# A hybrid streaming encoder layer on 8 cores: attention's DMAs issued by SP, the causal mask by a narrower value product, sums of squares on VectorE, scores three units ahead

## The chip, the cores and the metric

One Trainium2 chip, eight cores, one program on each. Every core computes one element of the batch (the prompt of 4096 tokens and the sample of 64 tokens of that element); the cores exchange nothing. The time is that of the slowest core, in microseconds on the device.

## The reference, cut to what matters

One trunk layer, for the prompt (T = 4096, no past) and for the sample (T = 64, 2048 cached positions):

```python
h = rmsnorm(x, norm1_g) * (1 + sc1) + sh1
u, v, c_q, c_kv, k_r = split(h @ w_in)          # widths 512, 512, 384, 256, 32
y_a = gelu(u) * (mask(w_s) @ gelu(v) + b_s)     # in chunks of 128 tokens
q = mla_queries(c_q)                            # 8 heads x (64 + 32), normed, rotary
ckv, krope = rmsnorm(c_kv), rope(rmsnorm(k_r))  # outputs too
k, vv = mla_keys_values(ckv, krope)             # 8 heads, keys 96 wide, values 64 wide
s = einsum(q, k) * SCALE
mask = (k_pos // 64) <= (q_pos // 64)           # causal over chunks of 64
y_b = softmax(where(mask, s, -max)) @ vv
x = x + g1 * (concat(y_a, y_b) @ w_out)
h2 = rmsnorm(x, norm2_g) * (1 + sc2) + sh2
x = x + g2 * ((silu(gate) * up) @ w_ffn_out)    # gate, up = split(h2 @ w_ffn_in), 2816 wide each
```

## The kernel before, in words

The prompt is cut into eight blocks of 512 tokens (blocks 1 to 8, four tiles of 128 rows each); block 0 is the sample (64 rows, 16 cached key tiles plus its own). The blocks run one after the other in one program with five engines whose orders are written out by hand; semaphores tie them. A class `Q` leaves out waits that are already known to hold.

Each block has, in this order: the v projection and gMLP, the latent projections with queries, keys and values (here the FFN-in products of the block before fill TensorE: `fill`, `a_fill`), then the **attention stage**, then the output projection with the residual (L1089 on TensorE, L1660 on VectorE), and the u projection of the next block (L865).

The attention stage is a loop over units u = h * G + gi: head h and key tile gi, with G key tiles a head (4 in block 1, then 8, 12, ... 32; in block 0 three groups). For one unit

- TensorE computes the transposed scores of 128 keys against up to 512 queries into one of the PSUM banks 2 to 5 (`scores`, L1044). It does so NLOOK = 2 units ahead of the value products.
- ScalarE takes the exp into one of four buffers in SBUF (`expo`, L1354) and, before it does, waits that the value product of four units earlier is done.
- TensorE multiplies by the values (L1072). The value tile holds 64 columns of values and 64 of ones, so the same product sums the softmax's denominators. For the last four key tiles of a head, the diagonal ones, query columns start at c0 = 0, 128, 256, 384, and keys 64 to 127 must not count for the first 64 of them: GpSimd writes zeros there in the exp's result (a memset of 64x64, L785), and the value product waits for `g_mz`.
- After a head's last unit VectorE takes the reciprocal (L1643) and scales (L1645). The banks 6 and 7 take turns by head.

Between the units `b_fill(n, u)` places other work by a planner (`b_entries`, `b_places`): a list in order, each entry with a cost, spread evenly over the units by the cost. For block n of the prompt it holds the FFN-out of block n-1 (176 products L896 in four passes of 44; entries `o`, with cost 1; the last one of a tile is followed by VectorE's `out_add`, L1524), the loads of x for block n+1 (`xl`), its sums of squares (`xs`, cost 3: ScalarE's square with an accumulator, L1139, then GpSimd's root, L683 and L686, then VectorE's scaling, L1488), the reload of x for the residual (`xr`), four groups of transposes into banks 0 and 1 with their modulation (`t1`, cost 3, L838 and L1498), and the loads of y for the adds (`xo`). Each engine walks the same list and does its own part. FFN-out of block 0 has two passes of 22, done in block 1.

SP issues the weights only. A ring of four slots of 1 MB (`ring_u`, `ring_v`, `ring_gu`, `ring_o`) brings each piece as soon as TensorE has used the piece four before it; each pass of FFN-out takes four pieces, so each piece waits for its like of the pass before. ScalarE issues all DMAs of the attention stage between its exps: at its start the store of the block's keys (L1186) and four stores of its values (L1188), the loads of x (L1368) and of y (L1203); after the exp of a head's fourth unit (third in block 0) the keys of the next head (L1173) and every second head the values of the next pair (L1180); the stores of y (L1213), which wait for the output adds; the reloads of x (L1232), which wait for the scaling of VectorE. What such an issue waits for, the exps behind it wait for too. Before the stage ScalarE also waits for its own stores of the last latent tiles.

Keys have two buffers in SBUF, by the parity of the head, values two by the parity of the pair. The keys and values of the block itself are in SBUF (KB, VB) already.

## Time and profile before

| what | us |
|---|---|
| time, median of 3 runs | 2852.16 (2847.59 to 2941.95) |
| profiled execution, its own time | 2849.58 |
| span of its slowest core (core 6), which the rows show | 2848.0 |
| spans of the eight cores | 2816.1 to 2848.0 |
| TensorE busy | 2147.4 |
| ScalarE / VectorE / GpSimd busy | 1122.8 / 893.2 / 481.6 |

The span runs from the first to the last instruction of a core. Times in the rows are microseconds from the span's start, where not marked ns. PE is TensorE's products, PEld its weight loads, ACT ScalarE, DVE VectorE, POOL GpSimd, SP SyncE; a q behind it (ACTq) marks an instruction that the engine's sequencer issues. L12 is line 12 of the kernel. Products are pipelined, so the time of a single one contains its way through the array, and busy time is the union of these times.

### The profile page before, as it was taken

To read this page: it belongs to the slowest core of one execution; us is meant where nothing else is said; L and a number is where in the kernel's file an instruction comes from. 1 tells how busy PE (TensorE), PEld (TensorE's weight loads), DVE (VectorE), ACT (ScalarE), POOL (GpSimd) and SP (SyncE) were. 2 spreads that over 40 slices of the span, in tenths; PEclk is the share of its full clock that TensorE was granted. 3 is DMA by queue.
4 is the path that set the end of the run, shared out by engine and by line. 5 is a ranking of instruction groups with operands and counts; after the bars stand their busy time and mean duration, and the time that the engine had idled before them with its cause. 6 is when DMAs were issued, how large, how long until landed. Compare 5 with 4: busy or idle time off the path is not lost.

```text
span 2848.0 us, 36906 instructions; the slowest of 8 cores (2816.1 to 2848.0 us)
## 1 busy us (share of the span) xinstructions
PE 2147.4 (75%) x10991; PEld 1002.9 (35%) x10991; DVE 893.2 (31%) x1181; ACT 1122.8 (39%) x2069; POOL 481.6 (17%) x1013
## 2 busy tenths in 40 slices
PE   6800004356499889889998988898889898999899
PEld 1200002234244335334443443353435344443344
DVE  0115202223534433343334323332333223332221
ACT  0110232322223423443374247435742586258720
POOL 0000003305115104102400320041004100230000
PEclk9855556567799889999999999998999999999999
DMA  7578995454743853674576366536653656355444
GB/s 212 181 235 267 294 276 168 143 169 140 250 143 133 251 196 113 212 236 150 161 222 216 106 198 202 198 114 203 197 203 112 188 189 204 124 169 171 146 133 155
DMA packets 210633, 525.43 MB, mean 184 GB/s; under 512 B 57797, under 2 KB 111621, under 8 KB 202886
## 3 DMA queue, kind: packets, MB, share of 16 engines
q1 hardware_dynamic: 124618, 365.55, 40.5%
q10 hardware_dynamic: 85824, 157.52, 17.7%
q8 instruction: 98, 1.61, 0.2%
q14 instruction: 93, 0.76, 0.1%
HBM read 434.85 MB, written 88.15 MB: 184 GB/s over the span
## 4 chain that ended last, share of the span: by engine, by line
PE 63%; DMA 11%; DVE 6%; POOL 6%; issue 5%; ACT 4%; ACTq 4%; SPq 2%; DVEq 0%; POOLq 0%
PE ps L881 18%; PE ps L896 11%; PE ps L1072 8%; PE ps L1044 8%; PE ps L1089 5%; POOL ST L686 4%; DMA AT<-w_ffn_in 3%; PE ps L811 3%; DVE CH L1643 2%; PE ps L920 2%; PE ps L1026 2%; ACTq L1188 2%; DMA AT<-w_ffn_out 2%; PE ps L865 1%; SPq L491 1%
## 5 line engine op out<-in xcount | busy, mean ns | idle before, releaser
L1354 ACT ACTIVATE CH<-ps 128x512 bf16<-128x512 f32 (+3 forms) x1176 | 628.6, 560 | 289.5 <-PE ps L1044 175.8
L881 PE MATMUL ps<-HF,FR 128*128 128x512 bf16 (+1 forms) x3168 | 660.6, 366 | 18.7 <-DVE UT L1541 8.1
L896 PE MATMUL ps<-FR,AT 128*128 128x512 bf16 (+1 forms) x1452 | 490.0, 396 | 23.0 <-DVE HA L1498 18.6
L881 PEld LDWEIGHTS ps<-HF,FR 128*128 128x128 bf16 x3168 | 292.3, 100 | 347.3 <-issue 41.7
L1072 PE MATMUL ps<-CH,VH 128*128 128x512 bf16 (+1 forms) x1024 | 360.7, 373 | 57.6 <-ACT CH L1354 57.1
L1044 PE MATMUL ps<-QT,KH 96*128 96x512 bf16 (+1 forms) x1024 | 360.2, 377 | 43.5 <-DMA KH<-s_k_s 36.8
L1643 DVE RECIPROCAL CH<-ps 64x512 f32<-64x512 f32 (+1 forms) x72 | 219.2, 3044 | 459.1 <-PE ps L1072 458.3
L1161 ACT ACTIVATE SG<-ps 128x512 f32<-128x512 f32 (+1 forms) x198 | 110.0, 556 | 447.2 <-PE ps L881 439.9
L686 POOL TENSOR_TENSOR ST<-ST,CF 128x1 f32<-128x1 f32 (+5 forms) x181 | 244.4, 1350 | 27.1 <-POOL ST L683 0.4
L1509 DVE TENSOR_TENSOR AT<-ps,SG 128x512 bf16<-128x512 f32 (+1 forms) x198 | 126.4, 638 | 383.4 <-PE ps L881 372.8
L838 PE MATMUL ps<-CB,VG 64*128 64x64 bf16 x8 | 0.9, 225 | 305.3 <-DVE VG L1488 304.4
L683 POOL TENSOR_SCALAR ST<-ST 128x1 f32<-128x1 f32 (+5 forms) x181 | 43.9, 242 | 1080.6 <-ACT VG L1139 435.1
L896 PEld LDWEIGHTS ps<-FR,AT 128*128 128x128 bf16 (+1 forms) x1452 | 145.0, 102 | 198.4 <-issue 58.9
L785 POOL MEMSET CH<- 64x64 bf16 x256 | 38.7, 153 | 858.6 <-ACT CH L1354 854.9
L1072 PEld LDWEIGHTS ps<-CH,VH 128*128 128x128 bf16 x1024 | 97.5, 104 | 193.9 <-issue 105.6
L1044 PEld LDWEIGHTS ps<-QT,KH 96*128 96x128 bf16 x1024 | 96.4, 103 | 146.3 <-issue 60.1
L1072 PE MATMUL ps<-CH,VB 128*128 128x256 bf16 (+4 forms) x264 | 81.7, 311 | 47.6 <-POOL CH L785 44.6
L1089 PE MATMUL ps<-WC,UT 128*128 128x512 bf16 (+1 forms) x264 | 76.9, 418 | 45.3 <-DVE YB L1645 45.3
L838 PEld LDWEIGHTS ps<-CB,VG 64*128 64x128 bf16 x8 | 0.5, 107 | 307.1 <-issue 307.1
L1524 DVE TENSOR_TENSOR XO<-ps,XO 128x512 f32<-128x512 f32 (+1 forms) x66 | 45.5, 690 | 200.8 <-PE ps L896 200.7
L1026 PE MATMUL ps<-WC,HA 128*128 128x288 bf16 (+3 forms) x528 | 85.8, 318 | 0.0
L1128 ACT ACTIVATE CH<-FR 128x2816 bf16<-128x2816 f32 x8 | 20.0, 2541 | 158.6 <-DMA FR<-w_ffn_in 158.6
(153 smaller groups left out, 2116.9 us busy)
## 6 DMA issues: line engine op xcount, KB each, us to landing
FR<-s_ffn_in SPq DMA_DIRECT2D x99, 1024.0 KB, 5.2
FR<-s_ffn_out SPq DMA_DIRECT2D x64, 768.0 KB, 4.8
FR<-s_ffn_out SPq DMA_DIRECT2D x64, 640.0 KB, 5.1
CH<-x_p ACTq DMA_DIRECT2D x48, 512.0 KB, 5.9
WC<-s_wout SPq DMA_DIRECT2D x9, 2048.0 KB, 9.3
FR<-w_ada SPq DMA_DIRECT2D x11, 1536.0 KB, 8.7
XO<-y_p ACTq DMA_DIRECT2D x64, 256.0 KB, 5.7
y_p<-XO ACTq DMA_DIRECT2D x64, 256.0 KB, 4.3
```

The lines of the kernel that those rows point to most:

```text
L686: e.tensor_tensor(out=ST(0, rows, o, (1, w)), in0=ST(0, rows, o, (1, w)), in1=CF(0, rows, C_MH, (1, w)), op=ALU.pow).then_inc(sem, 1)
L811: ins = e.matmul(PS[cb](0, 2, 0, (1, 512)), lhsT=CF(0, 128, C_SC + kc * 2, (1, 2)), rhs=t_(0, 128, o_ + cb * 512, (1, 512)), start=(kc == ...
L881: ins = e.matmul(PS[b](0, 128, 0, (1, B.NQ)), lhsT=FR(0, 128, base + (j % 2) * 2048 + kc * 256 + part * 128, (1, 128)), rhs=HF(0, 128, kc ...
L896: ins = e.matmul(PS[b](0, B.rows, 0, (1, 512)), lhsT=AT(0, 128, j * TB + tts[i] * B.rows, (1, B.rows)), rhs=FR(0, 128, base + (j - OCH[c][ ...
L1026: ins = e.matmul(PS[b](0, rows, 0, (1, w)), lhsT=HA(0, 128, kc * TB + s * rows, (1, rows)), rhs=WC(0, 128, wo + kc * w, (1, w)), start=(kc ...
L1044: ins = e.matmul(PS[b](0, rk, s_ * NQ + c0, (1, NQ - c0)), lhsT=keys(B, h, kt, rk), rhs=QT(0, 96, h * TB + c0, (1, NQ - c0)), start=True, ...
L1072: ins = e.matmul(PS[b](0, 128, c0, (1, NQ - c0)), lhsT=values(B, h, kt, rk), rhs=CHb(0, rk, pb + s_ * NQ + c0, (1, NQ - c0)), start=(gi == ...
L1089: ins = e.matmul(PS[b](0, rows, 0, (1, 512)), lhsT=src(0, 128, (g % 4) * TB + t * rows, (1, rows)), rhs=WC(0, 128, g * 1024 + half * 512, ...
L1161: e.activation(out=SG(0, 128, (j % 2) * 512, (1, B.NQ)), in_=PS[b](0, 128, 0, (1, B.NQ)), func=AF.Silu).then_inc(FREE[b], 1)
L1354: e.activation(out=CHb(0, rk, B_PT + ((B.u0 + u) % 4) * 512 + c0, (1, ncol)), in_=PS[b](0, rk, c0, (1, ncol)), func=AF.Exp, scale=SCALE).t ...
L1509: e.tensor_tensor(out=AT(0, 128, j * TB, (1, B.NQ)), in0=PS[b](0, 128, 0, (1, B.NQ)), in1=SG(0, 128, (j % 2) * 512, (1, B.NQ)), op=ALU.mul ...
L1643: e.reciprocal(out=rc, in_=PS[b](64 - y0, 64, 0, (1, NQ))).then_inc(S["v_rec"], 1)
```

## The change

- `b_entries` has new entries `xn` (VectorE's scaling of a tile), apart from `xs` (its sum of squares), with no cost for either; sums of tiles 0 and 1 stand before the last piece of pass 0 and those of tiles 2 and 3 inside pass 2; the transposes come before pass 3 as before. In block 0, which has no FFN-out, everything without cost falls into unit 0.
- The sum of squares is taken by VectorE in two instructions, a product of x with itself into SG and a reduction; GpSimd's root divides by D with its first instruction.
- GpSimd's memsets and the semaphore `g_mz` are gone. A diagonal value product is split: all 128 keys for the columns from c0 + 64 on, then 64 keys for the columns c0 to c0 + 63.
- NLOOK is 3.
- All DMAs of the attention stage are issued by SP, from a list `b_transfers` in order of units, in which the ring's pieces of FFN-out stand as well. SP carries out one entry after the other and waits for each one's own condition; but for ring pieces it waits for the first exp of the block. The keys of the next head stand at unit h * G + 1. The ring's loads of u and v for the next block, which stood directly behind the pieces of FFN-out, now come after the last stores of y.
- ScalarE issues nothing in the stage any more, and no longer waits for the latent stores; its issues of the other stages, those of block 0's cache and of the last FFN-out stay.

```diff
-NLOOK = 2
+NLOOK = 3
@@ def b_entries(n):
+    sums = [[("xs", t, 0), ("xs", t + 1, 0)] if nx else [] for t in (0, 2)]
+    norm = [[("xn", t, 0), ("xn", t + 1, 0)] if nx else [] for t in (0, 2)]
+    late = [("xr", t, 0) for t in range(min(2, BL[n].NT))] + [("t1", i, 0) for i in range(4) if nx]
     out = [("xl", 0, 0), ("xl", 1, 0)] if nx else []
-    out += o[0] + last[0] if o else []
-    out += [("xs", 0, 0), ("xs", 1, 0)] if nx else []
-    out += o[1] if o else []
+    if not o:
+        return out + sums[0] + norm[0] + [("xl", 2, 0), ("xl", 3, 0)] + sums[1] + norm[1] + late
+    out += o[0] + sums[0] + last[0] + norm[0] + o[1][:6]
     out += [("xl", 2, 0), ("xl", 3, 0)] if nx else []
-    out += last[1] if o else []
-    out += o[2] + last[2] if len(o) > 2 else []
-    out += [("xs", 2, 0), ("xs", 3, 0)] if nx else []
-    out += [("xr", t, 0) for t in range(min(2, BL[n].NT))]
-    out += [("t1", i, 0) for i in range(4)] if nx else []
-    out += o[3] + last[3] if len(o) > 3 else []
+    out += o[1][6:] + last[1]
+    if len(o) == 2:
+        return out + sums[1] + norm[1] + late
+    out += o[2][:18] + sums[1] + o[2][18:] + norm[1] + last[2] + late + o[3] + last[3]
     return out
-    cost = [{"o": 1, "t1": 3, "xs": 3}.get(e[0], 0) for e in E]
+    cost = [{"o": 1, "t1": 3}.get(e[0], 0) for e in E]
@@
+def b_transfers(n):
+    B, at = BL[n], {}
+    for u in range(B.NU):
+        for kind, a, z in BE[n][u]:
+            at[kind, a] = u
+            if kind == "o":
+                at["o", a, z[0]] = u
+    out = [(1, "kv", 0)] if n and n + 1 < NBLK else []
+    for p in range(len(BL[n - 1].passes) if n else 0):
+        out += [(at["o", p - 1, c] + 1 if p else 0, "ring", (p, c)) for c in range(4)]
+        out += [(at["xo", p], "xo", p)]
+        out += [(at["o", p] + 3, "yo", p)] if p + 1 < len(BL[n - 1].passes) else []
+    for t in range(4 if n + 1 < NBLK else 0):
+        out.append((at["xl", t], "xl", t))
+    for t in range(min(2, B.NT)):
+        out.append((at["xr", t] + 4, "xr", t))
+    for h in range(8):
+        if B.past and h < 7 or n + 1 < NBLK and BL[n + 1].past and n + 1 > 1 and h == 7:
+            out.append((h * B.G + 1, "k", h + 1))
+            if h in (0, 2, 4, 7):
+                out.append((h * B.G + 2, "v", h // 2 + 1))
+    return sorted(out, key=lambda x: x[0])
@@ sp_program, in the attention stage of block n
+            for k in range(max(0, NT - 2), NT):
+                q.wait_ge(S["st_c%d" % (k % 2)], 16 * tile_count(n, k))
+                q.wait_ge(S["st_r%d" % (k % 2)], 16 * tile_count(n, k))
+            for u, kind, a in b_transfers(n):
+                if kind == "ring":
+                    ring_o(n - 1, a[0], a[1])
+                    continue
+                sf, vf = after(("s", n, 0))
+                q.wait_ge(sf, vf)
...
+                elif kind == "k":
+                    if a == 8:
+                        q.wait_ge(S["st_k"], 64 + 16 * n)
+                        q.wait_ge(S["st_vb"], 256 + 64 * n)
+                    sf, vf = after(("s", n, (a - 1) * B.G))
+                    q.wait_ge(sf, vf)
+                    load_keys(e, q, n + a // 8, a % 8)
+                else:
+                    q.wait_ge(S["p_pv"], B.u0 + (2 * a - 2) * B.G)
+                    load_values(e, q, n + a // 4, a % 4)
             if n:
-                for p in range(len(BL[n - 1].passes)):
-                    for c in range(4):
-                        ring_o(n - 1, p, c)
+                store_y(e, q, n - 1, len(BL[n - 1].passes) - 1)
+            if n + 1 < NBLK:
+                ring_u(n + 1)
+                ring_v(n + 1)
+            for k in range(2, NT):
+                load_xr(e, q, n, k)
@@ pe_program, value product of a unit
+                pb = B_PT + ((B.u0 + u) % 4) * 512
                 if not B.s and gi >= G - 4:
-                    q.wait_ge(S["g_mz"], B.m0 + 4 * h + gi - (G - 4) + 1)
-                pb = B_PT + ((B.u0 + u) % 4) * 512
+                    kt, rk, c0 = grp[0]
+                    e.matmul(PS[b](0, 128, c0 + 64, (1, NQ - c0 - 64)), lhsT=values(B, h, kt, 128),
+                             rhs=CHb(0, 128, pb + c0 + 64, (1, NQ - c0 - 64)), start=(gi == 0), stop=False)
+                    grp = [(kt, 64, c0)]
@@ dve_program
+        def sum_in(n, t):
+            B = BL[n]
+            x_, x0, k = xe_buf(n, t)
+            x, sq = x_(0, B.rows, x0, (1, D)), SG(0, B.rows, 0, (1, D))
+            q.wait_ge(LDX[k], XL["xe", n, t][1])
+            q.wait_ge(S["v_sq1"], 2 * (B.c4 + t))
+            e.tensor_tensor(out=sq, in0=x, in1=x, op=ALU.mult).then_inc(S["v_sq1"], 1)
+            q.wait_ge(S["v_sq1"], 2 * (B.c4 + t) + 1)
+            e.tensor_reduce(out=ST(0, B.rows, 160 + t, (1, 1)), in_=sq, axis=AX.X, op=ALU.add).then_inc(S["v_sq1"], 1)
```

## Rows read from the trace of the kernel before

**Rows 1.** Attention stages: window, length, busy PE PEld DVE ACT POOL, PEclk, DMA, GB/s.

```profile
719.50:776.00 56.50, 30.91 (x144) 10.43 (x141) 31.66 (x24) 18.67 (x42) 8.28 (x40) 0.76 0.77 249
924.20:1018.00 93.80, 75.23 (x338) 33.90 (x335) 40.59 (x34) 37.51 (x73) 8.30 (x40) 0.85 0.75 223
1162.80:1267.70 104.90, 87.78 (x402) 39.01 (x399) 40.68 (x34) 56.20 (x105) 8.23 (x40) 0.89 0.73 218
1412.40:1526.80 114.40, 97.72 (x465) 43.68 (x463) 40.70 (x35) 74.16 (x137) 7.82 (x40) 0.94 0.72 221
1671.50:1799.90 128.40, 111.80 (x529) 49.49 (x527) 40.95 (x35) 91.79 (x169) 7.74 (x40) 0.95 0.68 212
1944.50:2089.10 144.60, 127.18 (x594) 55.58 (x591) 40.84 (x35) 110.47 (x201) 8.24 (x40) 0.94 0.65 201
2234.30:2391.90 157.60, 142.38 (x657) 61.37 (x655) 41.25 (x35) 126.79 (x233) 8.55 (x40) 0.95 0.62 194
2535.40:2699.30 163.90, 152.37 (x689) 66.25 (x687) 34.51 (x23) 139.35 (x257) 4.67 (x32) 0.97 0.53 161
```

**Rows 2.** Timeline of ScalarE, block 8.

```profile
2540.16 3.23 ACT L1354 ACTIVATE CH<-ps 128x512 bf16<-128x512 f32 x6 [0.86 <-PE ps L1072]
```

**Rows 3.** What TensorE waited for, whole span: us in total, times, longest.

```profile
PE ps L1072 <- ACT CH L1354: 57.1, 33, 5.2
PE ps L1089 <- DVE YB L1645: 45.3, 9, 9.4
PE ps L1072 <- POOL CH L785: 44.6, 27, 9.2
...
PE ps L1044 <- DMA KH<-s_k_s: 36.8, 7, 15.1
...
PE ps L896 <- DVE HA L1498: 18.6, 6, 4.1
...
PE ps L1044 <- DMA KH<-s_k_p: 5.8, 2, 3.7
```

**Rows 4.** The same for block 1, 719.5 to 776.

```profile
PE ps L1072 <- POOL CH L785: 21.1, 6, 9.2
```

**Rows 5.** Timeline of ScalarE, start of block 3: start us, us, what, idle before.

```profile
1161.98 4.43 ACTq L1188 DMA_DIRECT2D s_v_p<-VB  x4
1166.77 1.28 ACT L1354 ACT_TABLE_LOAD   x1 [4.70 <-issue]
1166.88 2.28 ACTq L1368 DMA_DIRECT2D CH<-x_p  x2
...
1169.19 2.00 ACTq L1203 DMA_DIRECT2D XO<-y_p  x2
...
1171.64 0.33 ACTq L1173 DMA_DIRECT2D KH<-s_k_p  x1
```

**Rows 6.** Timeline of TensorE, ahead of block 1's stage and about block 3's start.

```profile
711.81 0.69 PE L881 MATMUL ps<-HF,FR 128*128 128x64 bf16 x15
...
1155.98 7.07 PE L881 MATMUL ps<-HF,FR 128*128 128x512 bf16 x32
...
1168.81 0.59 PE L1072 MATMUL ps<-CH,VH 128*128 128x512 bf16 x1 [3.83 <-ACT CH L1354]
```

**Rows 7.** Groups by line and form: busy us, mean ns of one, idle before.

```profile
L1643 DVE RECIPROCAL CH<-ps 64x512 f32<-64x512 f32 x64 | 214.7, 3355 | 431.6 <-PE ps L1072 430.8
L1072 PEld LDWEIGHTS ps<-CH,VH 128*128 128x128 bf16 x1024 | 97.5, 104 | 193.9 <-issue 105.6
L1645 DVE TENSOR_TENSOR YB<-ps,CH 64x512 bf16<-64x512 f32 x64 | 44.1, 688 | 6.7
L1591 DVE TENSOR_REDUCE ST<-CH 128x8 f32<-128x512 f32 x32 | 21.7, 678 | 4.2 <-ACT CH L1293 4.2
L1475 DVE TENSOR_TENSOR CH<-FR,WC 128x1024 bf16<-128x1024 f32 x8 | 9.4, 1221 | 1.0 <-DMA FR<-w_out 0.9
```

**Rows 8.** Loads of keys issued between 1160 and 1185 us.

```profile
DMA to landing us min/median/max: 5.3/6.4/7.5
```

More of the change, by code:

```diff
@@ new lines, in store_kv @@
+    def store_kv(e, q, dst, F, kt0, count):
+        q.wait_ge(S["st_k"], 16 * count)
+        q.wait_ge(S["st_vb"], 64 * count)
+        e.dma_start(out=s_k[dst].d(kt0 * 128, (F, 96), (96 * F, 8), (1, 512)), in_=KB(0, 96, 0, (512, 8), (1, 512))).then_inc(S["st_k"], 16)
+        for p in range(4):
+            e.dma_start(out=s_v[dst].d(p * F // 128 * 192 * 128 + kt0 * 192, (F // 128 * 192, 128), (192, 4), (1, 192)),
+                        in_=VB(0, 128, p * 192, (768, 4), (1, 192))).then_inc(S["st_vb"], 16)
@@ new lines, in out_rows, with load_x1 @@
+    def out_rows(m):
+        return y_s if BL[m].s else y_p
+    def load_x1(e, q, m, p):
+        B = BL[m]
+        half, tts, _ = B.passes[p]
+        for i, tt in enumerate(tts):
+            o = oc_index(m, p, i)
+            k = o % 4
+            q.wait_ge(STX[tt], x1_count(m, tt))
+            q.wait_ge(STY[k], y_count(o - 4) if o >= 4 else 0)
+            e.dma_start(out=XO(0, B.rows, k * 512, (1, 512)),
+                        in_=out_rows(m).d((B.t0 + tt * B.rows) * D + half * 512, (D, B.rows), (1, 512))).then_inc(LDO[k], 16)
@@ new lines, in store_y, with load_xr @@
+    def store_y(e, q, m, p):
+        B = BL[m]
+        half, tts, _ = B.passes[p]
+        for i, tt in enumerate(tts):
+            k = oc_index(m, p, i) % 4
+            sf, vf = after(("o", m, p, i))
+            q.wait_ge(sf, vf)
+            e.dma_start(out=out_rows(m).d((B.t0 + tt * B.rows) * D + half * 512, (D, B.rows), (1, 512)),
+                        in_=XO(0, B.rows, k * 512, (1, 512))).then_inc(STY[k], 16)
+    def load_xr(e, q, n, t):
+        B = BL[n]
+        x_, x0 = XC[t]
+        if t < 2 and n + 1 < NBLK:
+            q.wait_ge(S["v_xn1"], BL[n + 1].c4 + t + 3)
+        elif t < 2:
+            q.wait_ge(S["v_xn2"], B.c4)
+            q.wait_ge(STX[t], x1_count(n - 1, t))
+        else:
+            last = oc_index(n - 1, len(BL[n - 1].passes) - 1, len(BL[n - 1].passes[-1][1]) - 1)
+            for o in range(last - 3, last + 1):
+                if o >= 0:
+                    q.wait_ge(STY[o % 4], y_count(o))
+            q.wait_ge(STX[t], x1_count(n - 1, t))
+        src = x_s if B.s else x_p
+        e.dma_start(out=x_(0, B.rows, x0, (1, D)), in_=src.d((B.t0 + t * B.rows) * D, (D, B.rows), (1, D))).then_inc(LDX[t], 16)
@@ L1234, in act_program @@
-        sum_in(0, 0)
         stage_u(0)
@@ L1336, in act_program @@
             G = B.G
-            if not B.s and n + 1 < NBLK:
-                sf, vf = after(("kT", n, NT - 1))
-                q.wait_ge(sf, vf)
-                sf, vf = after(("vv", n, NT - 1))
-                q.wait_ge(sf, vf)
-                store_kv(0, SEQ, B.past, 4 + n - 1)
-            for t in range(max(0, NT - 2), NT):
-                q.wait_ge(S["st_c%d" % (t % 2)], 16 * tile_count(n, t))
-                q.wait_ge(S["st_r%d" % (t % 2)], 16 * tile_count(n, t))
             def expo(u):
```

193 lines of the change are left out of this document (60 added, 133 removed).

## The prediction

> **What bounds the kernel now.** I read the busy time by stage first [rows 1], with a look at how densely exps can follow each other [rows 2]; then what TensorE waited for [rows 3, 4], then the timelines around the start of an attention stage [rows 5, 6], and last the durations of what is moved [rows 7, 8].
>
> Block n has a stage of attention; rows 1 give those of blocks 1 to 8 in order. In blocks 2 to 8 TensorE is busy 75.2 of 93.8 us up to 152.4 of 163.9: 907.6 us of stages hold 113 us of idle TensorE. The reader is to see that nothing else comes near the length of a stage: ScalarE has 139 of 164 at most, VectorE 41. Exps overlap: six take 3.23 us, 0.54 each [rows 2], against 0.58 for a step of TensorE in block 8. So TensorE bounds these stages, and its waits count nearly one for one. Block 1 differs: 30.9 busy of 56.5, VectorE 31.7, and after it 9.4 more for the last reciprocal. Block 0 waits for keys.
>
> By releaser [rows 3] the waits are: exps 57.1 us, the last reciprocal 45.3, POOL's mask 44.6 (21.1 of it in block 1 [rows 4]), keys from HBM 36.8 in block 0 and 5.8 later, and the modulation of the next block 18.6. Rows 5 and 6 show the largest kind: ScalarE issues four value stores for 4.43 us, then loads its table, exps once, issues two loads of y for 2.00 us; meanwhile the first value product waits 3.83 us.
>
> The granted clock is 0.76 in block 1 and 0.85 to 0.97 later [rows 1]. What that costs: a product of 512 columns takes 0.217 us at 2.4 GHz (32 of them in 7.07 us, less the last one's tail [rows 6]). Block 3 has 8 heads of twice 8 full key tiles and four diagonal ones (1280 columns, 0.54 us), 176 FFN products and 32 transposes (1.9 us in all): 16 x (1.74 + 0.54) + 38.2 + 1.9 = 76.6 us. It was busy 87.8. The same sum for blocks 2 to 8 leaves 64 us of work done at 1.2 GHz instead of 2.4, 0.57 us for each us of idle (64/113).
>
> **The change part by part**, against the span of 2848.0 us.
>
> *Waits that go.* Without the memset, and with ScalarE free of DMA issues, sums of squares and a step further ahead, a value product waits for an exp only at the start of a stage. Outside block 1: 57.1 + 44.6 - 21.1 = 80.6 us, taken as 80. Left at each start is score, table load 1.28, exp some 0.6: the first value product comes some 2.7 us after the first score, 1.0 us of it covered by nothing; for seven blocks +7. Block 8, which stores no keys, already starts like that.
>
> *Narrower value products.* 256 diagonal products become two each (w-64 columns, then 64 columns on 64 rows). The columns are the same. 15 products of 64 columns take 0.69 us [rows 6], 0.045 each where 64 columns of a wide one cost 0.027: 256 x 0.025 = +6.5. No row has a change between 128 and 64 rows at this pace. The columns being the same and an instruction more, it can't be below nothing; above, a weight load that nothing hides is 0.10 us [rows 7], so 0 to +26. I take the 64-column row, the nearest.
>
> *Sums of squares.* ScalarE loses its square of a tile. VectorE gets [rows 7] a product of 1024 elements, 1.22 us, and a reduction, twice the 0.68 us of 512 elements less a fixed part, 1.2; 2.5 us with the hop, 10 a block. In blocks 4 to 7 that lies in VectorE's 74 to 116 idle us [rows 1]. In block 2 the first two sums (5 us, right behind a reciprocal) hold the FFN bank at the end of pass 0 for some 2 us, in block 3 one: +3. If all 33 tiles lay bare it would be +82; below nothing it can't be. The four tile normalisations move ahead of the fourth pass, so the reciprocal at three quarters of the stage falls before the last transposed chunk, whose bank is wanted 6 FFN products later than now: of the 18.6 us I keep 8 (block 2: 6, block 3: 1.5), -10.5. The first tile of all costs 1.2 us more, half hidden by the rotary table's load: +0.7.
>
> *DMAs to SP.* They now stand in one line, each waiting at its place. At the start of blocks 2 to 7 this line is: first exp (2.7 us), two loads of y (2.0), two of x (2.3), the key store and four value stores (0.4 + 4.43) [rows 5]; only then head 1's keys, at 11.8 us. Keys issued there land in 5.3 to 7.5 us [rows 8]; I take the lower, as less is still in flight by then: 17 us. Now they are issued at 8.8 us (1171.64 against a stage from 1162.8). TensorE wants them at unit G - 3, with G the key tiles (8, 12, ... 28): at 2.7 + (G - 3) x step, the step being 0.434 + 0.217 x 188/8G, so 1.07 us in block 2 and 0.61 in block 7. That is 8.1, 10.4, 12.5, 14.3, 16.1 and 17.9 us. The first value waits removed above thus come back as waits for keys: 9 + 7 + 4.5 + 3 + 1 + 0 = +24.5. Bounds: landing at 12 us gives +6, at 25 us +67. This is the stall that is next in line. In block 2, with 8.5 us a head, SP also stands behind the ring's slots and the y stores; its key waits go from 5.8 to some 8: +2. The last y stores are now ahead of the ring's next loads, so the x loads behind them come no later.
>
> A rule speaks against this part. Keys of 192 KB issued on ScalarE land in 5.3 to 7.5 us while SP's weights are on their way [rows 8]. The Trainium skill (DMA: Bandwidth & Descriptors, Queues, rings and completion order) says that each DMA engine takes turns between the rows of queues that have work, and that SP and ACT have one row each. By that, keys lose their own turn and stand behind whole weight loads, the first rival below; the same page (Issuing engines are not separate DMA queues) has it that several issuers save only issue time, by which the sum stands.
>
> *Block 1* becomes VectorE's: 8 x (3.36 + 0.69 + 0.1) = 33.2 [rows 7], sums 10, normalisations 3, modulation 4.3, adds 1.4: 52, behind 5 us for the first head and 2 for bubbles: 59 us to the output projection, where it is 56.5 + 9.4 = 65.9 now. -6.5 (bounds -13, where sums hide, and +5, where the last two tiles stall TensorE for their whole 7.5 us).
>
> *Block 0*: keys are asked for after a head's first exp and not its third, two exps of some 0.6 to 0.9 us over the later heads, -8; but all eight tile steps are now placed in unit 0, so TensorE stands at the first transposes till two rounds of loads are through. -4, bounds -10 and +8.
>
> *Clock.* Idle in blocks 2 to 8 was 113 us; left are 7 + 24.5 + 8 + 8 + 3 and some 3 at transposes, 54. At 0.57 each the loss falls from 64 to 31: -33. Bounds: nothing comes back (0), or all (-64).
>
> *Sum*: -80 - 10.5 - 33 + 7 + 24.5 + 2 + 6.5 + 3 + 0.7 - 6.5 - 4 = -90. Span 2758. The profiled execution's own time was 1.6 us above its span and 2.6 below the median of the runs: 2762 us. The 45 us of last reciprocals, the preamble and the projection and FFN-in stages between are untouched.
>
> **Rivals.**
> *Keys late.* Standing behind 640 to 768 KB of weights costs a key load some 3 us more at the 218 GB/s of block 3 [rows 1]. Stages start at 20 us instead of 17 (6 x 3) and the 12 head changes of blocks 2 and 3 lose 1.5 each: +36, with the clock +57, so 2819 us. For it: block 2 already waits. Against: later heads have 10 us or more.
> *VectorE becomes the bound in blocks 2 to 5 as well.* The 10 us a block lie bare there: +40 less the 3 counted, with the clock +58, so 2820 us. For it: reciprocals sit in line ahead of the bank's release. Against: VectorE is busy 41 of 94 us at most.
> *The clock doesn't follow.* Its losses stay at 64: 2795 us. For it: block 7 idles 10% of its time against block 4's 15% and has 0.95 against 0.94. Against: block 8, with the least idle share, has 0.97.
> *Slower: SP is held up.* A wait in SP's line for an output add behind a reciprocal, or for a tile's normalisation, holds the next head's keys, in each of the 49 head changes of blocks 2 to 8. Its price is 1.57 us for each us of wait. From 90/(49 x 1.57) = 1.2 us a change it eats the gain; at 3 us a change it is +231 on the forecast, 2993 us. Against: from block 4 on a head takes 12 to 19 us and such a wait 4 to 5.
>
> **How the numbers follow.** Forecast 0.70, late keys 0.11, VectorE 0.05, clock 0.10, SP held up 0.04. The bounds (keys -18 to +42, clock -31 to +33, narrow products -6 to +20, blocks 0 and 1 -13 to +23) seldom meet: 2712 to 2824 leaves out 2 in 10. A measurement tells about 2%, 57 us, from no change: faster means below 2795. That is the forecast, its upper tail excepted, and half of the clock's case and a part of the others: 0.80; within 2%: 0.15; slower: 0.05.
>
> **What would show it.** Right: no wait of a value product but at starts; blocks 5 to 8 some 14 to 21 us shorter each, block 3 nine, block 2 no shorter; a wait of scores for keys of 4 to 9 us once in blocks 2 to 4, at unit G - 3; block 1 bound by VectorE without a gap; clock 0.97 or more from block 5 on. Wrong: waits for keys at more than one head of blocks 4 to 8, FFN products waiting for output adds, or a clock as before with idle gone.

## The result

Over 13 runs each on one chip, the changed kernel takes 2822.27 us (median) where the kernel before takes 2848.36; the ratio is 0.9915, with a 95% interval from 0.9895 to 0.9934. The change gains 0.85%, some 24 us, where 90 were forecast. The sign is right, but the gain that was forecast is more than three times too large. The time lies within 2% of no change, an outcome to which the prediction gave 0.15 where faster had 0.80, and it is inside the range by 2 us at the slow end (2824).

The profile after (own time 2836.86 us) shows core 0 as the slowest; the rows before were of core 6. The spans of its cores after, those of cores 3 and 4 being next to the middle:

```profile
core 0: 2835.3 us, clock 0.859
...
core 3: 2808.9 us, clock 0.863
core 4: 2809.7 us, clock 0.870
...
core 6: 2808.9 us, clock 0.868
...
```

The middle of the eight (the mean of the fourth and fifth) is 2809.3 us, where it was 2827.5 in the profile before; core 6 went from 2848.0 to 2808.9. So core 6 itself makes the change look larger than it is, as it was the slowest before and not after. I compare core 6 with core 6 below, since the forecast's terms are of its rows, and judge every version by its ratio. In some runs the cores of one die have a lower clock; the medians below contain such runs, the ratios and their intervals don't.

The attention stages of blocks 1 to 8 on core 6 after, columns as in [rows 1]; each window again ends with the last value product:

```profile
710.30:774.00 63.70, 52.98 (x176) 17.20 (x173) 43.53 (x33) 15.08 (x34) 5.40 (x8) 0.50 0.58 167
921.30:1020.30 99.00, 76.11 (x362) 32.66 (x367) 49.70 (x43) 33.81 (x65) 5.04 (x8) 0.90 0.67 199
1165.10:1271.00 105.90, 89.36 (x425) 38.70 (x431) 49.70 (x42) 52.84 (x97) 5.04 (x8) 0.92 0.68 202
1416.70:1526.40 109.70, 100.05 (x487) 44.20 (x495) 49.86 (x43) 71.51 (x129) 5.04 (x8) 0.95 0.72 211
1672.10:1791.60 119.50, 112.81 (x550) 50.28 (x559) 49.99 (x42) 90.22 (x161) 5.04 (x8) 0.97 0.68 206
1936.00:2071.00 135.00, 127.91 (x613) 56.95 (x623) 50.49 (x43) 108.73 (x193) 5.04 (x8) 0.96 0.63 195
2215.60:2360.60 145.00, 139.96 (x676) 62.96 (x687) 50.45 (x43) 124.15 (x225) 5.04 (x8) 0.99 0.61 192
2505.80:2658.50 152.70, 150.75 (x707) 67.27 (x719) 34.16 (x23) 139.59 (x257) 0.00 (x0) 1.00 0.50 153
```

Read the first two numbers after the window. In blocks 2 to 8 the stages add up to 866.8 us (907.6 in [rows 1]), TensorE's busy time to 796.9 (794.5). Idle time fell from 113 to 70 us as it should. The busy time didn't fall, although the clock rose in every one of these stages and is 1.00 in block 8. The same products at a higher clock take less; something was added that the busy time contains. That is the question of this case.

What TensorE of core 6 waited for, after, as in [rows 3]:

```profile
...
PE ps L1174 <- DMA KH<-s_k_p: 46.7, 9, 11.7
PE ps L1222 <- DVE YB L1666: 42.5, 9, 7.1
...
PE ps L1174 <- DMA KH<-s_k_s: 34.6, 7, 20.2
...
PE ps L968 <- DVE CH L1506: 14.0, 2, 10.2
...
PE ps L1026 <- DVE HA L1516: 5.6, 4, 2.6
PE ps L1206 <- ACT CH L1401: 5.2, 7, 0.9
```

The 57.1 us of exps and 44.6 of masks have become 5.2 here and 0.5 at the first product of a pair (L1201); HA went from 18.6 to 5.6; the keys of the past went from 5.8 to 46.7; the transposes of the next block's tiles (L968, L838 before) went from 6.0 to 14.0.

The added busy time stands in the timeline of TensorE (core 6, block 8, after), at the end of a head:

```profile
2562.11 0.35 PE L1201 MATMUL ps<-CH,VB 128*128 128x448 bf16 x1
2562.39 0.20 PE L1206 MATMUL ps<-CH,VB 64*128 64x64 bf16 x1
2562.53 0.39 PE L1174 MATMUL ps<-QT,KH 96*128 96x512 bf16 x1
```

Products overlap, so read from start to start. From the 448 columns to the 64 it is 0.28 us, and from the 64 columns to the next score 0.14, 0.42 for the pair. A single product of 512 columns has 0.217 [rows 6]. The weight loads are of this size (same core, block 8, groups by form):

```profile
L1201 PEld LDWEIGHTS ps<-CH,VB 128*128 128x128 bf16 x32 | 3.2, 98 | 2.7
...
L1206 PEld LDWEIGHTS ps<-CH,VB 64*128 64x128 bf16 x32 | 3.0, 92 | 8.7 <-issue 8.7
```

Both steps are longer than their columns need by about one such load. The start of the load says the same. The load of 64 rows starts only with its own product, not with the product of 448 columns ahead of it:

```profile
2562.39 0.09 PEld L1206 LDWEIGHTS ps<-CH,VB 64*128 64x128 bf16 x1 [0.24 <-issue]
```

Against one product a pair costs 0.20 us more, so 256 of them at this pace are 51 us, where the forecast had 6.5.

The trace of the kernel before already had such a step, at half the clock: in block 0 a head ends with a value product of 64 rows behind eight scores of 96 rows and 64 columns each (core 6, before).

```profile
604.86 0.61 PE L1044 MATMUL ps<-QT,KH 96*128 96x64 bf16 x8
605.40 0.23 PE L1072 MATMUL ps<-CH,VB 64*128 64x64 bf16 x1
605.56 0.26 PE L1044 MATMUL ps<-QT,KB 96*64 96x64 bf16 x1
```

Eight such scores take 0.43 us from start to start (604.43 to 604.86 for the eight value products ahead of them), here it is 0.54; and the 64 columns of the short product, 0.05 us at this pace, take 0.16. That is 0.11 us more on either side. Weights of 64 columns do it too: in block 1 of the kernel before, at 2.4 GHz, two FFN products on weights of 128 rows and 64 columns (at 741.20 on core 6) start 0.16 us behind a score of 128 columns, which needs 0.05, and take 0.55 us for 1024 columns, which need 0.43.

### The profile page after: what moved, and what is told of

Its sections match the earlier page's. It is cut to its first block, busy times and chain, and to the rows that moved or that the text cites. A ratio compares the mean times of both kernels' runs of the same rounds, so it can differ in the third digit from the quotient of the medians.

```text
span 2835.3 us, 36629 instructions; the slowest of 8 cores (2797.0 to 2835.3 us)
## 1 busy us (share of the span) xinstructions
PE 2191.1 (77%) x11053; PEld 1020.8 (36%) x11247; DVE 970.7 (34%) x1247; ACT 1100.2 (39%) x2003; POOL 447.3 (16%) x757
## 4 chain that ended last, share of the span: by engine, by line
PE 65%; DMA 12%; DVE 7%; issue 4%; SPq 4%; POOL 3%; ACT 3%; ACTq 1%; DVEq 0%; POOLq 0%; another core or an unknown queue 0%
PE ps L1011 21%; PE ps L1026 9%; PE ps L1174 8%; PE ps L1206 7%; PE ps L1222 5%; DMA AT<-w_ffn_in 3%; PE ps L941 3%; DMA KH<-s_k_p 2%; PE ps L1156 2%; POOL ST L825 2%; DVE CH L1664 2%; PE ps L1050 2%; DMA AT<-w_ffn_out 2%; SPq L589 2%; PE ps L995 2%
## 5 line engine op out<-in xcount | busy, mean ns | idle before, releaser
L1401 ACT ACTIVATE CH<-ps 128x512 bf16<-128x512 f32 (+3 forms) x1176 | 637.5, 560 | 318.9 <-PE ps L1174 287.2
L1011 PE MATMUL ps<-HF,FR 128*128 128x512 bf16 (+1 forms) x3083 | 663.9, 370 | 25.6 <-DVE UT L1560 10.4
L1026 PE MATMUL ps<-FR,AT 128*128 128x512 bf16 (+1 forms) x1400 | 482.6, 399 | 12.8 <-DVE HA L1516 5.6
L822 POOL TENSOR_SCALAR ST<-ST 128x1 f32<-128x1 f32 (+5 forms) x181 | 52.2, 288 | 1946.1 <-DVE ST L1499 987.3
L1206 PE MATMUL ps<-CH,VH 128*128 128x512 bf16 (+1 forms) x998 | 343.8, 366 | 7.0 <-ACT CH L1401 5.2
L968 PE MATMUL ps<-CB,VG 64*128 64x64 bf16 x8 | 0.9, 225 | 307.9 <-DVE VG L1506 307.0
L968 PEld LDWEIGHTS ps<-CB,VG 64*128 64x128 bf16 x8 | 0.5, 107 | 309.7 <-issue 309.7
L1174 PE MATMUL ps<-QT,KB 96*128 96x256 bf16 (+4 forms) x264 | 84.0, 320 | 0.5
L1201 PE MATMUL ps<-CH,VB 128*128 128x448 bf16 (+3 forms) x256 | 76.3, 298 | 1.3 <-ACT CH L1401 0.5
```

The source lines that it names most:

```text
L1011: ins = e.matmul(PS[b](0, 128, 0, (1, B.NQ)), lhsT=FR(0, 128, base + (j % 2) * 2048 + kc * 256 + part * 128, (1, 128)), rhs=HF(0, 128, kc ...
L1026: ins = e.matmul(PS[b](0, B.rows, 0, (1, 512)), lhsT=AT(0, 128, j * TB + tts[i] * B.rows, (1, B.rows)), rhs=FR(0, 128, base + (j - OCH[c][ ...
L1174: ins = e.matmul(PS[b](0, rk, s_ * NQ + c0, (1, NQ - c0)), lhsT=keys(B, h, kt, rk), rhs=QT(0, 96, h * TB + c0, (1, NQ - c0)), start=True, ...
L1206: ins = e.matmul(PS[b](0, 128, c0, (1, w)), lhsT=values(B, h, kt, rk), rhs=CHb(0, rk, pb + s_ * NQ + c0, (1, w)), start=(gi == 0 and s_ == ...
L1401: e.activation(out=CHb(0, rk, B_PT + ((B.u0 + u) % 4) * 512 + c0, (1, ncol)), in_=PS[b](0, rk, c0, (1, ncol)), func=AF.Exp, scale=SCALE).t ...
```

## The experiments

The runs stand in the order in which they tell the story. "The same chip" means one set of runs that shares those of the kernel before.

### What the narrower value product costs

Three kernels on the changed one, which differ in the second product (and its start flag). The first two leave the mask out, the third leaves it out for keys 64 to 95.

```diff
 a_two_of_128
-                    grp = [(kt, 64, c0)]
+                    grp = [(kt, 128, c0)]
 p_rows_96
-                    grp = [(kt, 64, c0)]
+                    grp = [(kt, 96, c0)]
 a_one_product
-                if not B.s and gi >= G - 4:
...
-                    grp = [(kt, 64, c0)]
...
+                    ins = e.matmul(PS[b](0, 128, c0, (1, NQ - c0)), lhsT=values(B, h, kt, rk),
```

> The changed kernel, but the second, 64-column product of a diagonal unit takes all 128 keys and not the first 64; this leaves out the mask, so the result differs there. Theory A (height): what costs is the change between products of 128 rows and of 64 rows, whose weight loads lie bare on both sides (in the changed kernel a pair takes some 0.20 us more than the single product did, about 50 us over 256 pairs). Then the pair falls to the price of the wide part plus some 0.045 us, and the kernel to 2775 to 2790 us. Theory B (short product): any product of 64 columns is too short to hide the 128-row weight load behind it (about 0.10 us); then half of the price stays and the kernel is at 2795 to 2805 us. Theory C (the pair isn't the cost; blocks 0 and 1 and late keys are): within 8 us of the changed kernel's 2822 us.

> The changed kernel with one value product of full width and 128 rows in a diagonal unit, and no mask at all; the mask is left out of the computation. It gives the price of the whole narrowing, and the floor for any other way to mask. Theory A and B alike: 256 pairs at 0.20 us are gone, some of the clock comes back with block 1 (fewer instructions per unit), 2765 to 2780 us. Theory C: 2810 us or more, since by the forecast's own figure the narrowing was worth 6.5 us.

> The changed kernel with 96 rows of keys in the second product of a diagonal unit in place of 64; the mask of rows 64 to 95 is left out of the computation. It asks which change of rows costs: scores have 96 rows and values 128, and these follow each other at full pace in every kernel. My theory: 96 rows behave as 128, the weight load is hidden again, and the kernel is at 2770 to 2785 us with some 190 and 60 ns for a pair of 448 and 64 columns. Rival: any load of fewer rows than the product before it lies bare, or any second product on other weights of the same unit does; then it is at 2810 to 2830 us like the changed kernel.

Measured: two products of 128 rows 2774.0 us, ratio 0.9732 (0.9618 to 0.9846); one product 2771.19, 0.9725 (0.9668 to 0.9782); 96 rows 2773.9, 0.9761 (0.9735 to 0.9787). Theory A holds and the other two fall: with 128 or 96 rows in the second product nearly the whole price is gone. The timelines at the same place, two of 128 rows first, then 96 rows:

```profile
2501.95 0.35 PE L1201 MATMUL ps<-CH,VB 128*128 128x448 bf16 x1
2502.14 0.19 PE L1206 MATMUL ps<-CH,VB 128*128 128x64 bf16 x1
2502.17 0.38 PE L1174 MATMUL ps<-QT,KH 96*128 96x512 bf16 x1
```

```profile
2504.00 0.35 PE L1201 MATMUL ps<-CH,VB 128*128 128x448 bf16 x1
2504.19 0.19 PE L1206 MATMUL ps<-CH,VB 96*128 96x64 bf16 x1
2504.22 0.38 PE L1174 MATMUL ps<-QT,KH 96*128 96x512 bf16 x1
```

The load of the 96 rows starts with the product ahead of its own:

```profile
2504.00 0.10 PEld L1206 LDWEIGHTS ps<-CH,VB 96*128 96x128 bf16 x1
```

Here the steps are 0.19 and 0.03 us: 0.22 for the pair, as much as the single product. The weight load behind a product of 64 columns is hidden as long as both use 96 or 128 rows. Next to a product of 64 rows it isn't, on either side.

The Trainium skill (TensorE: Matmul & The Clock Gate, The mechanism) says that a weight load is pulled ahead of running products when it goes to other rows of the array or to the background buffer, and in its list that it overlaps only when the rows differ. The trace agrees with the first as far as 96 and 128 rows go, not with the second: these share rows, and the load of the 96 rows at 2504.00 runs beside the product of 128 rows that starts then. Why 64 rows are an exception no run here shows.

The other way round, the pair on the kernel before:

```diff
 b_narrow (on the kernel before; the memsets of GpSimd go)
-                    q.wait_ge(S["g_mz"], B.m0 + 4 * h + gi - (G - 4) + 1)
+                    e.matmul(PS[b](0, 128, c0 + 64, (1, NQ - c0 - 64)), lhsT=values(B, h, kt, 128),
...
+                    grp = [(kt, 64, c0)]
```

> The kernel before with the two narrower value products in place of the memset, and nothing else. Theory A: the memset's waits go (44.6 us) and the pairs cost 45 to 50 us: 2840 to 2860 us, no gain. Theory C, with the sizes of the forecast: 44.6 us of waits gone, 6.5 back, some 20 of the clock returned: 2785 to 2795 us.

Measured: 2879.32 us, ratio 1.0109 (1.0077 to 1.0142). Slower than before, and slower than the 2860 us of my own theory. The reason is in the waits for the exp on core 6:

```profile
PE ps L1069 <- ACT CH L1350: 57.0, 33, 5.0
...
PE ps L1064 <- ACT CH L1350: 15.9, 13, 6.1
```

L1064 is the first product of a pair, L1069 every other value product; 73 us in all. So of the 102 us for exps and masks in [rows 3] only 29 went, and the pairs cost some 50. Of the 44.6 us put down to the mask, 15.9 are waits for a late exp that come back under their own name; the other 29 needed both, a late exp and the memset behind it, or are hidden by the longer pairs, which these rows don't separate.

### What the move of the DMAs and the lead are worth

```diff
 d_sp_alone (the changed kernel less three parts)
-NLOOK = 3
+NLOOK = 2
...
+                    q.wait_ge(S["g_mz"], B.m0 + 4 * h + gi - (G - 4) + 1)
...
+            e.activation(out=j_(0, B.rows, j0, (1, D)), in_=x_(0, B.rows, x0, (1, D)), func=AF.Square, scale=D ** -0.5,
+                         accum_out=ST(0, B.rows, 160 + t, (1, 1))).then_inc(S["v_sq1"], 2)
 m_sums_act: the same with NLOOK = 3
 b_look3: the kernel before with NLOOK = 3
```

In `d_sp_alone` the new order and cost of the tile steps (`b_entries`) and the earlier place of the keys stay with the move; no run has the move without them.

> The kernel before with the attention's DMAs moved to SP and the order of the tile steps as changed, and nothing else: memset mask, sums on ScalarE, scores two units ahead. Theory of the forecast: the waits for exps (51 to 57 us) were ScalarE's DMA issues, so they nearly all go and come back in part as 40 to 50 us of waits for keys; the mask's waits of 39 to 45 us stay. 2815 to 2840 us: the move alone gains little, and it gains with the lead of three, which alone gained nothing either. Rival: the waits for exps come from the lead of two; then under a third of them goes and, with late keys on top, the kernel is slower than before, 2860 us or more.

> The kernel with DMAs on SP alone (2762 us), and scores three units ahead in place of two; memset mask and sums on ScalarE as before. It is at the same time the changed kernel without its pairs and without its sums on VectorE. My theory: once ScalarE issues no DMAs, a lead of two leaves some 16 us of waits for exps, most of them at starts, so the lead of three is worth 0 to 10 us: 2750 to 2765 us. That gives the gain of the whole change to the move of the DMAs, and makes the 30 us of mask waits of the kernel with memset and sums on VectorE (2796 us) the work of the sums, for whose result GpSimd waits in line ahead of its memsets. Rival: those mask waits belong to the lead of three; then 2785 us or more.

> The kernel before with scores three units ahead of the value products and nothing else. Its waits for exps (57 us) come from DMA issues on ScalarE of 2 to 6 us at a time, which a unit more of lead (0.4 to 1 us) covers in small part; its waits for the mask (45 us) are of single steps and are covered more. My theory: 25 to 40 us of waits go, 2800 to 2825 us with the clock. Rival: the unit of lead alone does what the whole change was to do with the waits (80 us and the clock): under 2780 us.

Measured: the move with the new order of tile steps 2761.74 us, ratio 0.9712 (0.9693 to 0.9730); with the lead of three 2757.78, 0.9717 (0.9689 to 0.9745); the lead alone 2858.89, 0.9975 (0.9926 to 1.0025). Both of my figures for the first and the third were wrong. The move with its order gains 82 us, not 10 to 35, and the lead of three gains nothing that these intervals show, with it or without (alone it could be 21 us at most). The waits of `d_sp_alone`, core 6:

```profile
PE ps L1184 <- DMA KH<-s_k_p: 35.1, 9, 8.7
...
PE ps L1212 <- ACT CH L1418: 15.6, 17, 1.5
...
PE ps L1212 <- POOL CH L925: 2.1, 4, 0.6
PE ps L1184 <- POOL CH L925: 1.6, 1, 1.6
```

The memsets are still there, yet their 44.6 us of waits are 3.7, and the 57.1 for exps are 15.6. Most exps had waited behind ScalarE's DMA issues, and memsets behind such exps. But not all was the issues: the second longest mask wait of the kernel before, in block 1, stood behind ScalarE's square of a tile of x that hadn't landed (core 6):

```profile
763.11 1.06 ACT L1139 ACTIVATE CH<-CH 128x1024 bf16<-128x1024 f32 x1 [7.18 <-DMA CH<-x_p]
765.77 0.59 PE L1072 MATMUL ps<-CH,VB 128*128 128x512 bf16 x1 [7.70 <-POOL CH L785]
```

That wait, and the 12 us by which those for HA fell (18.6 to 6.9), may as well be owed to the order of the tile steps. With the lead of three the waits for exps fall to 9.3 us and those for the past keys rise to 50.3: scores run ahead, so keys are wanted a unit earlier.

### The sums of squares

```diff
 a_sums_act (on the changed kernel), x_sums_act (on a_exp_bias, below)
-                    elif kind == "xs":
-                        sum_in(n + 1, a)
...
+            e.activation(out=j_(0, B.rows, j0, (1, D)), in_=x_(0, B.rows, x0, (1, D)), func=AF.Square, scale=D ** -0.5,
...
+                for kind, a, z in b_fill(n, u):
+                    if kind == "xs":
+                        sum_in(n + 1, a)
 a_memset (on the changed kernel): one product, and
+                    e.memset(CHb(64, 64, B_PT + ((B.u0 + u) % 4) * 512 + (gi - (G - 4)) * 128, (1, 64)), 0.0).then_inc(S["g_mz"], 1)
```

> The changed kernel with the sums of squares of the input tiles back on ScalarE and nothing else undone. In the kernel whose mask is a bias of the exp the same edit gave 17 us, most of it in block 1 (62.5 to 54.1 us) and block 0. My theory: the pairs don't bear on it, 2800 to 2812 us, 10 to 22 us faster than the changed kernel. Rival: block 1 is held by its pairs and their low clock as much, and nothing is gained until these go: 2817 us or more.

> The kernel with the mask by a bias of the exp, and the sums of squares of the input tiles back on ScalarE (one instruction a tile instead of a product and a reduction on VectorE); everything else is left. The forecast's figures for the move were: 5 us in blocks 0, 2 and 3, nothing from block 4 on, and in block 1 up to 10 us of VectorE's line, now seen as a stall of 10 us at the first transposes. By those it is 5 to 15 us faster than the same kernel with the sums on VectorE. Rival: the sums were no cost anywhere, and ScalarE, which now has two exps per diagonal unit and 1.2 us more per tile, makes the value products wait: 0 to 10 us slower.

> The changed kernel with the mask of before: one value product per diagonal unit, behind a memset of 64 x 64 probabilities on GpSimd; everything else (DMAs on SP, sums on VectorE, scores three units ahead) as changed. Theory A: with a unit more of lead the memset is done before its product wants it, so of the 44.6 us of mask waits under 10 come back and the kernel is at 2770 to 2790 us, faster than the changed kernel by 30 to 50. Rival: the memset's chain (exp, hop, GpSimd behind its roots, hop) is longer than the lead in the short blocks, the waits of block 1 (21 us) stay whole and the later ones by half; then 2800 to 2815 us.

Measured: sums back on ScalarE in the changed kernel 2808.64 us, 0.9885 (0.9870 to 0.9900), which against 0.9915 is 9 us; the intervals touch, and both were measured on different chips. With the mask by a bias it is 2757.63 against 2774.44 on one chip, 0.9674 (0.9640 to 0.9708) against 0.9729 (0.9694 to 0.9764): 16 us. The memset with sums on VectorE: 2795.58, 0.9806 (0.9750 to 0.9862), which lies between the figures of the theory and of its rival, and against m_sums_act, from which it differs in the sums alone but which ran on another chip, 25 us. The waits of block 1 in a_memset (core 6) show two of the paths:

```profile
PE ps L978 <- DVE CH L1513: 11.6, 1, 11.6
...
PE ps L1212 <- POOL CH L925: 8.4, 1, 8.4
```

L978 is the first transpose, which waits for the tiles' normalisation behind the sums. L1212 is a value product whose memset stands on GpSimd behind the root of a sum that VectorE hasn't taken yet. In m_sums_act the waits for L925 are 1.7 us over the whole span, and 31.4 in a_memset. So the rival for a_memset was right that mask waits stay, for a reason that neither theory had.

### Another mask

```diff
 a_exp_bias (on the changed kernel; one value product again)
...
+                if not B.s and u % G >= G - 4:
+                    ins = e.activation(out=CHb(0, 128, B_PT + ((B.u0 + u) % 4) * 512 + c0, (1, 64)), in_=PS[b](0, 128, c0, (1, 64)), func=AF.Exp,
+                                       scale=SCALE, bias=CF(0, 128, C_MH + 20, (1, 1)))
+                    c0, ncol = c0 + 64, ncol - 64
```

> The whole computation, with the mask made by ScalarE: in a diagonal unit the exp of the first 64 columns is an instruction of its own whose bias is -500 for keys 64 to 127, so their probabilities are zero; the value product is again one of 128 rows, and neither memset nor pair is left. My theory: it costs 256 short exps on an engine that is not the bound, and no wait of TensorE; 2770 to 2785 us, as the kernel with one product and no mask (2771), and faster than the memset with three units of lead (2796), whose mask waits are 30 us on core 0. Rival: the second exp lengthens the chain from score to value product by some 0.3 us where units are short (blocks 1 and 2 and the ends of heads), and waits for exps come back: 2790 to 2810 us.

Measured: 2774.44 us, 0.9729 (0.9694 to 0.9764), the time of the kernel without any mask. The column C_MH + 20 holds 0 for partitions 0 to 63 and -500 for the others. 256 short exps more on ScalarE cost nothing that these runs can tell.

### The place of the keys in SP's line

The timeline of SP's issues, changed kernel, core 6, start of block 3 (the stage begins at 1165.1):

```profile
1167.72 0.81 SPq L550 DMA_DIRECT2D XO<-y_p  x2
1168.62 0.85 SPq L589 DMA_DIRECT2D CH<-x_p  x2
1169.63 0.34 SPq L533 DMA_DIRECT2D s_k_p<-KB  x1
1170.02 7.19 SPq L535 DMA_DIRECT2D s_v_p<-VB  x4
1177.25 1.08 SPq L520 DMA_DIRECT2D KH<-s_k_p  x1
...
1188.48 0.32 SPq L589 DMA_DIRECT2D FR<-s_ffn_out  x1
1188.89 0.38 SPq L520 DMA_DIRECT2D KH<-s_k_p  x1
```

The first keys are issued 12.2 us into the stage (the last two lines are of the next head, for later). The score that wants them starts at:

```profile
1183.42 0.58 PE L1174 MATMUL ps<-QT,KH 96*128 96x512 bf16 x1 [8.70 <-DMA KH<-s_k_p]
```

That is 18.3 us into the stage. In blocks 2 to 7 these waits are 11.65, 8.70, 6.74, 4.62, 5.11 and 2.99 us, 39.8 in all, each at the third unit from the end of the first head.

```diff
 x_keys_first (on a_exp_bias)
-            out.append((h * B.G + 1, "k", h + 1))
+            out.append((h * B.G + 0.5 if h else -1, "k", h + 1))
...
-                out.append((h * B.G + 2, "v", h // 2 + 1))
+                out.append((h * B.G + 2 if h else -0.5, "v", h // 2 + 1))
 s_keys_early (on x_sums_act; keys and values of head 1 behind the four ring loads)
-            out.append((h * B.G + 1, "k", h + 1))
+            out.append((h * B.G + 1 if h else 0, "k", h + 1))
...
-                out.append((h * B.G + 2, "v", h // 2 + 1))
+                out.append((h * B.G + 2 if h else 0, "v", h // 2 + 1))
-    return sorted(out, key=lambda x: x[0])
+    return sorted(out, key=lambda x: (x[0], x[1] != "ring" and x[1:] not in (("k", 1), ("v", 1)), x[1] != "ring"))
 s_look2: s_keys_early with NLOOK = 2
 d_keys_early: the order of s_keys_early in d_sp_alone
```

> The kernel with the mask by a bias of the exp, and SP's line reordered: the keys and values of head 1 stand ahead of everything else of the stage, and those of the later heads ahead of the other transfers of their unit. My theory, that keys are late because they stand in SP's line behind y and x loads and the key store: of 46 us of waits for keys in blocks 1 to 8 some 10 are left (block 2 wants them 8 us into the stage), of 33 to 37 us in block 0 some 12 less, and with the clock it is 30 to 50 us faster than the same kernel without the reordering. Rival, that keys are late because the queue and its engines are full of weights: waits shrink by under 15 us and the time by under 10.

> The kernel with the mask by a bias of the exp and the sums on ScalarE (2758 us), and in SP's line the keys and values of head 1 right behind the four loads of FFN weights of unit 0, ahead of the y and x loads and the key store; the other heads' loads stay where they are. In the reordering that lost 41 us these four weight loads had come to stand behind the keys' wait for the first exp, and TensorE waited 79 us for them. My theory, that the keys of head 1 are late by their place in the line: of the 52 us of waits for keys in blocks 1 to 8 under 20 are left, of 31 us in block 0 under 20, none for FFN weights appear, and with the clock it is 25 to 50 us faster: 2710 to 2735 us. Rival, that the four weight loads of 1 MB each, issued just before, hold the engines, so keys land late wherever they stand in the line: waits fall by under 15 us, 2745 us or more.

> The kernel with keys early, sums on ScalarE and the mask by a bias of the exp (2735 us), with scores two units ahead in place of three. Theory: with the DMAs off ScalarE a lead of two is nearly enough; but the two exps of a diagonal unit follow each other, so some waits at the ends of heads come back: 2735 to 2750 us. Rival: the lead of three is what keeps the waits for exps away, and 30 to 50 us return: 2765 us or more.

> The kernel with DMAs on SP alone (memset mask, sums on ScalarE, lead of two; 2762 us), and the keys and values of head 1 right behind the four loads of FFN weights of unit 0. The reordering gave 23 us to the kernel with the mask by a bias. My theory: the same here, waits for keys in blocks 1 to 8 from 35 to under 25 us and 2735 to 2745 us; then the best version needs one part of the change only, with its line of DMAs in another order. Rival: with the shorter lead the keys are wanted a unit later, so less is won: 2750 us or more.

Measured: x_keys_first 2815.9 us, 0.9885 (0.9855 to 0.9915), 44 us slower than its base (0.9729). Its waits on core 6:

```profile
PE ps L1030 <- DMA FR<-s_ffn_out: 79.7, 8, 12.1
PE ps L1178 <- DMA KH<-s_k_s: 20.9, 6, 5.3
PE ps L1178 <- DMA KH<-s_k_p: 17.1, 6, 5.6
```

The waits for keys fell as expected. But an entry that waits for the first exp now stood ahead of the four loads of FFN weights, which until then had waited for nothing, and TensorE waited 79.7 us for these. It is the rival "SP is held up" of the prediction, made by hand.

With the keys behind these four loads s_keys_early has 2734.82 us, 0.9611 (0.9592 to 0.9630), 18 us less than its base by the ratios (0.9674), and 25 to 50 were expected: 29.3 us of waits for the keys of the past are left, not under 20. Head 1's keys no longer make anyone wait, but head 2's do, since the four value stores behind them hold SP for 9.76 us:

```profile
1149.01 0.32 SPq L520 DMA_DIRECT2D KH<-s_k_p  x1
1149.42 0.38 SPq L527 DMA_DIRECT2D VH<-s_v_p  x1
...
1152.59 9.76 SPq L535 DMA_DIRECT2D s_v_p<-VB  x4
...
1164.05 0.38 SPq L520 DMA_DIRECT2D KH<-s_k_p  x1
```

The lead of two makes no difference here either: 2733.49 us, 0.9619 (0.9603 to 0.9635). And the kernel with the DMAs on SP, the new order of tile steps and the keys early, and no other part of the change, reaches 0.9632 (0.9613 to 0.9651), with 2735.6 us for the slowest span of its profiled run. These three are the best versions; they can't be told apart.

## Why the prediction was wrong

By its own terms, on core 6 where not said otherwise:

- *Waits that go, -80 us.* Right: 101.7 us of waits for exps and masks [rows 3] became 5.7, and in blocks 2 to 8 they are one of 0.5 to 0.9 us a stage, as foretold. That part of the mask waits was late exps was not seen, but the two had been summed.
- *Narrower value products, +6.5 us.* This is the step that failed: it measured 51 us (256 x 0.20), and m_sums_act against a_sums_act (0.9717 and 0.9885) gives 48 of the whole time. The forecast took the step of 64-column products that all have 128 rows, "the nearest", and its own sentence that no row shows a change between 128 and 64 rows at this pace was the warning; block 0 of the same trace shows the change at 1.2 GHz, with 0.11 us on each side. Its upper bound was one bare load per pair, +26; there are two, one on each side of the short product. An operation that no row had been read for was bounded too narrowly. It shows in every block: each of blocks 5 to 8 got 9 to 13 us shorter and not 14 to 21, and 32 pairs are 6.4 us a block.
- *Sums of squares, +3 us, and block 1, -6.5 us.* The +3 was right where it was placed: at the end of pass 0 TensorE waits for an output add behind the sums 2.80 us in block 2 and 0.74 in block 3, and not at all with the sums on ScalarE. Mis-sized was the rest, above all block 1: the sums cost 9 to 16 us in all. Block 1 was to be 59 us long and VectorE's without a gap. It is 70.8 to the output projection (65.9 before), and VectorE is busy for 50.0 of it. TensorE spends its attention stage at 1.2 GHz (0.50 in the row above, 0.76 in [rows 1]) and is busy for 53.0 of 63.7 us, where it was for 30.9 of 56.5; and it stands 10.20 us for the tiles of the next block, behind sums and normalisations. With sums on ScalarE, still with pairs (a_sums_act), that stall is 4.1 us and the stretch to the output projection 58.1. With neither pairs nor such sums (x_sums_act) the stage is 54.1 us, at a clock of 0.75.
- *Keys late, +24.5 us and 2 more.* The right mechanism, in the right unit of each block, too small: 39.8 us at the starts, and 6.9 at other heads where 8 were expected. The four value stores held SP for 7.19 us where they had held ScalarE for 4.43 [rows 5], and the keys landed in some 6 us and not in 5.3: 18.3 us into block 3's stage for 17; in blocks 6 and 7 it is over 20.
- *Modulation, -10.5 us.* 18.6 became 5.6, -13: right.
- *Block 0, -4 us.* 60.4 became 60.0 (first score to last value product): inside its bounds. TensorE waits 20.2 us once for head 1's keys, behind four loads of x, and less at each later head.
- *Clock, -33 us.* Right mechanism, and somewhat more. Blocks 2 to 8 were busy 794.5 us with 64 of loss; take the 45 us of their 224 pairs from 796.9 and 752 are left, 21 more than the 731 that the full clock would give, so 43 us of the loss came back for 43 us less of idle. From block 5 on it is 0.97, 0.96, 0.99 and 1.00, where 0.97 or more was foretold.
- *The sum.* For blocks 2 to 8 the parts of the forecast give some -81 us, and they measured -41. The pairs are 39 of the 40 that are missing; late keys (+15) and the clock and the modulation (-10, -2.5) nearly cancel. Block 1 took 11 us more than foretold, and block 0 four. In all core 6 is 39 us shorter. The rest lies between the cores: core 6 was 20 us above the middle of the eight in the profile before, and in the profile after it is at the middle.

Of the rivals, none came true as such. That two of them have the measured time (late keys 2819, VectorE 2820) is chance: neither had the pairs. Late keys were a part of it (15 of the 36 us that rival had), far more by the line than by the queue. The keys issued at 1188.89, 0.41 us behind 768 KB of weights, landed in 4.5 us; all 55 loads of past keys on core 6 land in 3.4 to 10.1 us, 5.9 in the median, where it was 2.4 to 10.4 and 5.3 before. The rule of the Trainium skill (DMA: Bandwidth & Descriptors, Queues, rings and completion order) by which they would lose their turn of their own and stand behind the weights isn't borne out by these rows, beyond the 0.6 us of the median. The sums on VectorE make TensorE wait above all in blocks 0 and 1, and for 3.5 us in blocks 2 and 3.

What stays open: why the array treats 64 rows otherwise than 96; what the move of the DMAs and the order of the tile steps are worth each; and the price of the sums in the changed kernel itself, 9 us with intervals that touch, 16 and 25 in its relatives.

## What to carry to other kernels

Before a product is cut in two, ask whether its pieces keep the height of their neighbours, look through the whole trace for the same change of height (here it stood in block 0), and price what no row shows from above by one bare weight load on each side. A mask is cheapest on an engine with time to spare, and here a bias in the exp was free. When DMAs are gathered on one queue, put each wait behind everything that needn't wait, and look what stands behind the slow stores; and test the parts of a change one by one, since here one (the DMAs on SP with the new order) gave 82 us and two others took some 58 back.

## What was not expected of the hardware

- A product of 64 rows beside products of 128 and 96 rows costs 0.09 us before it and 0.11 after it at 2.4 GHz, and 0.11 on each side at 1.2; one of 96 rows costs nothing. Products on weights of 64 columns pay about the same (0.11 and 0.12 us).
- The same four value stores (192 KB each) hold the issuing engine longer on SP: in blocks 2 to 7 for 4.4 to 5.6 us on ScalarE and for 6.7 to 8.6 on SP (up to 9.76 in s_keys_early). In block 1 it is 7.75 and 7.25 us.
- Waits named after GpSimd's memset (44.6 us) went to 3.7 when ScalarE stopped issuing DMAs and the tile steps had their new order, with the memsets in place.
